# Another order for the start, the recurrence and the gate stage in a fused decoder layer on eight cores: x behind the weights, conv_half ahead of lru, centring from PSUM four blocks ahead

**Trace summary.** The page is one execution under the profiler, slowest core; times in us unless marked ns, Lnnn a source line. Parts: engine busy times, 40 slices in busy tenths (PEclk is TensorE's granted clock), DMA queues, the critical chain, the costliest instruction groups (busy, mean ns, idle before and its releaser), DMA issues.

```text
span 778.8 us, 11566 instructions; the slowest of 8 cores (763.5 to 778.8 us)
## 1 busy us (share of the span) xinstructions
PE 667.1 (86%) x3384; PEld 301.1 (39%) x3384; DVE 459.1 (59%) x583; ACT 384.3 (49%) x559; POOL 245.2 (31%) x254
## 2 busy tenths in 40 slices
PE   7657579997997997989989787588899999999982
PEld 3223234443443443433434333233444444444430
DVE  3152463878586675785767868666633564454453
ACT  3323525565564663663666576355624345434341
POOL 3342202436244353353354331455515000000000
PEclk9678779999999998998999999899999999999997
DMA  8960003534536435345373645641292652123111
GB/s 205 213 155 1 0 1 97 98 88 88 103 123 123 136 83 136 80 96 124 92 162 78 157 102 162 192 124 53 62 238 91 164 158 83 59 84 105 58 55 58
DMA packets 52284, 83.47 MB, mean 107 GB/s; under 512 B 9760, under 2 KB 31136, under 8 KB 51504
## 3 DMA queue, kind: packets, MB, share of 16 engines
q1 hardware_dynamic: 42176, 62.95, 27.0%
q0 software_dynamic: 10048, 19.78, 15.4%
HBM read 81.10 MB, written 30.24 MB: 143 GB/s over the span
## 4 chain that ended last, share of the span: by engine, by line
PE 47%; DVE 20%; issue 13%; ACT 12%; DMA 5%; POOL 1%; DVEq 1%; ACTq 0%; SPq 0%; POOLq 0%
PE psg L542 15%; PE psg L453 15%; PE psg L565 7%; DVE xb L960 6%; PE psg L517 3%; DMA ring<-w_in 3%; DVE xb L954 3%; DVE mixB L968 2%; ACT L700 2%; ACT th L700 2%; PE psg L576 2%; ACT bxb L686 2%; PE psg L477 2%; DMA xrow<-x_p 2%; DVE cvh L937 1%
## 5 line engine op out<-in xcount | busy, mean ns | idle before, releaser
L453 PE MATMUL psg<-uT,ring 128*128 128x512 bf16 x1024 | 256.5, 404 | 31.7 <-DMA ring<-w_in 12.2
L453 PEld LDWEIGHTS psg<-uT,ring 128*128 128x128 bf16 x1024 | 102.2, 102 | 169.3 <-issue 69.3
L1168 POOL TENSOR_TENSOR T<-maskb,w_sb 128x1152 bf16<-128x1152 bf16 x32 | 70.7, 2212 | 116.0 <-PE psg L486 114.3
L517 PE MATMUL psg<-uT,ring 128*128 128x512 bf16 x256 | 60.5, 386 | 17.7 <-DVE cvN L983 10.3
L1175 POOL TENSOR_TENSOR asq<-aa 128x512 f32<-128x512 f32 x32 | 35.7, 1116 | 122.0 <-ACT aa L724 122.0
L686 ACT ACTIVATE bxb<-psg 128x512 bf16<-128x512 f32 x32 | 42.1, 1325 | 51.8 <-PE psg L453 51.8
L486 PE MATMUL psg<-vI,T 128*128 128x512 bf16 x288 | 67.5, 378 | 0.0
L565 PE MATMUL psg<-wpg_sb,h1T 128*128 128x512 bf16 (+1 forms) x272 | 61.5, 379 | 2.3 <-ACT h1T L778 2.3
L928 DVE SCALAR_TENSOR_TENSOR vch<-th,psg 128x512 bf16<-128x512 f32 x32 | 21.9, 684 | 70.2 <-ACT th L700 70.2
L542 PE MATMUL psg<-wo_sb,mixB 128*128 128x512 bf16 x256 | 60.5, 379 | 0.0
L542 PE MATMUL psg<-wo_sb,cvN 128*128 128x512 bf16 x240 | 57.0, 379 | 0.0
(11 more groups left out here) (173 smaller groups left out, 1060.0 us busy)
## 6 DMA issues: line engine op xcount, KB each, us to landing
ring<-w_in POOLq DMA_DIRECT2D x40, 256.0 KB, 6.0
xrow<-x_p SPq DMA_DIRECT2D x16, 512.0 KB, 20.1
cscr<-stage SPq DMA_DIRECT2D x32, 256.0 KB
cvN<-cscr SPq DMA_DIRECT2D x8, 1024.0 KB, 11.2
cvh<-x_p SPq DMA_DIRECT2D x16, 512.0 KB, 4.6
y_p<-cvh SPq DMA_DIRECT2D x16, 512.0 KB, 3.5
vscr<-vch SPq DMA_DIRECT2D x8, 512.0 KB, 2.8
vI<-vscr SPq DMA_DIRECT2D x32, 128.0 KB
```

What stands on the lines that cost most here:

```text
L453: i = pe.matmul(ps[:], lhsT=w[:, kc * 128:(kc + 1) * 128], rhs=uT[:, kc, nt * TN:(nt + 1) * TN], start=(kc == 0), stop=(kc == 7))
L517: i = pe.matmul(ps[:].rearrange("p (n q) -> p n q", q=128), lhsT=slot_of(32 + c)[:, kc * 128:(kc + 1) * 128], rhs=uT[:, kc, :].rearrange(" ...
L1168: pool.tensor_tensor(out=T[i_ % 2][:].rearrange("p a (b c) -> p (a b) c", c=32), in0=maskb[:].unsqueeze(1).to_broadcast([128, 36, 32]), in ...
```

**Old kernel.**

| | us |
|---|---|
| runs: lowest, median | 774.38, 774.93 |
| the profiled execution, its time | 780.37 |
| its span, slowest core (7) | 778.8 |
| its fastest core (3) | 763.5 |
| busy on core 7: PE, DVE, ACT, POOL | 667.1, 459.1, 384.3, 245.2 |
| start of the units to the end of the gate stage, core 7 | 562 |
| mixed and embedding stage, core 7 | 217 |

**Computes.**

```python
def _layer(h, p, buf_a, buf_b, h0, ...):
    u = _rmsnorm(h, g_norm)
    z = u @ w_in.astype(u.dtype)
    a_val = z[..., :W_A]
    a_glu = z[..., W_A:2 * W_A]
    a_gate = z[..., 2 * W_A:3 * W_A]
    b_x = z[..., 3 * W_A:3 * W_A + W_B]
    b_gate = z[..., 3 * W_A + W_B:]
    v = a_val * jax.nn.sigmoid(a_glu)
    v, new_a = _causal_dwconv(v, buf_a, w_dw_a, b_dw_a)
    v = jax.nn.silu(_layernorm(v, ln_g, ln_b)) * jax.nn.silu(a_gate)
    xb, new_b = _causal_dwconv(b_x, buf_b, w_conv_b, b_conv_b)
    yb, h_last = _rglru(xb, h0, w_r, b_r, w_i, b_i, lam)
    yb = yb * jax.nn.silu(b_gate)
    mix = jnp.concatenate([v, yb], axis=-1) @ w_out.astype(u.dtype)
    h = h + mix
    pe = (p.astype(h.dtype) @ w_pe.astype(h.dtype)) * jax.nn.sigmoid(h @ w_pg.astype(h.dtype))
    h = h + pe
```

**Change tried.**

1. **Start.** SP holds x tile 2 until the fifth weight piece has landed and tile 3 until the sixth. POOL issues pieces 3 to 5 straight behind the roots of tile 0, pieces 6 and 7 behind the roots of blocks 4 to 7; the mask loads and the first two taps come later. The root is taken for each block by itself, and DVE normalises all blocks. Two of the four transposes of a unit stand ahead of bg, with their scaling, two behind it; tile 3 is done the same way in unit 2. lru(0) moves behind the normalisations.
2. **conv_half ahead of lru** on DVE in units 8, 12, 16, 20 and 28 to 31 (`HALF_FIRST`). `thg` of units 28 and 29 lives in the `th` buffers, and bg's tanh of 30 and 31 waits for a `mixB` two units older.
3. **Unit 31.** PE projects bg before `stats(31)`; ACT copies the mean behind bg's tanh; DVE subtracts and runs lru(29) behind bg_silu.
4. **Gate stage.** The mean stays in PSUM, in the two `psS` banks by turns, and `center` reads it there; the spread root goes into a bank of the ring, key ("es", r). Centres run four blocks ahead. On ACT `silu_ln(n-3)` comes before `silu_gate(n)`, with one copy in place of two for each group.

```diff
+HALF_FIRST = [len(LATE_AT[u]) > 0 or u >= 28 for u in range(NU)]
...
-        return thg[u % 2] if u < NU - 2 else th[u % 2]
+        return th[u % 2] if u in (NU - 4, NU - 3) else thg[u % 2]
...
                 if r == 0:
                     pe.wait_ge(v_rln, 1)
                     pe.wait_ge(d_esel, 16)
-                else:
-                    pe.wait_ge(a_nat, 2 * r)
-                pe.matmul(psS[0][:], lhsT=esel_sb[:, r, :], rhs=mean_i[:], start=True, stop=True)
-                pe.matmul(psS[1][:], lhsT=esel_sb[:, r, :], rhs=rstd_i[:], start=True, stop=True).then_inc(e_es, 1)
+                elif r >= 2:
+                    pe.wait_ge(v_sub, 8 * (r - 1))
+                pe.matmul(psS[r % 2][:], lhsT=esel_sb[:, r, :], rhs=mean_i[:], start=True, stop=True)
+                ps = bank(("es", r))
+                pe.matmul(ps[:], lhsT=esel_sb[:, r, :], rhs=rstd_i[:], start=True, stop=True).then_inc(e_es, 1)
...
                 for j, (c, nt) in enumerate(A1_AT[u]):
                     inproj(c, nt, ("av", c, nt), e_av)
                     inproj(8 + c, nt, ("ag", c, nt), e_ag)
                     if u < 4 and j == 0:
                         conv_b(u)
-                    if u == 2:
-                        turn_x(12 + 2 * j)
-                        turn_x(13 + 2 * j)
-                        if j == 1:
-                            turn_xs()
+                if u < 3:
+                    turn_x(4 * u + 4)
+                    turn_x(4 * u + 5)
                 for i_ in EARLY_AT[u]:
                     conv_a(i_)
                     if i_ == 1:
...
                     gates(u)
                 inproj(32 + u // 4, u % 4, ("bg", u), e_bg)
-                if u < 2:
-                    turn_x(4 * u + 4)
-                    turn_x(4 * u + 5)
+                if u == NU - 1:
+                    stats(NU - 1)
+                if u < 3:
+                    turn_x(4 * u + 6)
+                    turn_x(4 * u + 7)
+                if u == 2:
+                    turn_xs()
                 if BG_FIRST[u]:
                     gates(u)
-                if u < 2:
-                    turn_x(4 * u + 6)
-                    turn_x(4 * u + 7)
...
                 act.wait_ge(e_bg, u + 1)
-                if u >= NU - 2:
+                if u in (NU - 4, NU - 3):
                     act.wait_ge(v_v, NU)
+                elif u >= NU - 2:
+                    act.wait_ge(v_mixB, u - 3)
                 elif u >= 2:
...
             def spread_copy(r):
                 act.wait_ge(e_es, r + 1)
                 if r >= 2:
-                    act.wait_ge(v_sub, 8 * (r - 1))
                     act.wait_ge(p_mul, 8 * (r - 1))
-                act.activation(out=mnat[r % 2][:], in_=psS[0][:], func=AF.Copy).then_inc(a_nat, 1)
-                act.activation(out=rnat[r % 2][:], in_=psS[1][:], func=AF.Copy).then_inc(a_nat, 1)
+                act.activation(out=rnat[r % 2][:], in_=bank_of[("es", r)][:], func=AF.Copy).then_inc(a_nat, 1)
...
             for n in range(NU + 3):
-                if n < NU:
-                    silu_gate(n)
                 if n == 3:
                     spread_copy(0)
-                if n % 8 == 5 and n < 24:
-                    spread_copy(n // 8 + 1)
+                    silu_gate(3)
                 if 0 <= n - 3:
                     silu_ln(n - 3)
+                if n < NU and n != 3:
+                    silu_gate(n)
+                if n % 8 == 6 and n < 24:
+                    spread_copy(n // 8 + 1)
...
             def center(n):
                 r = n // 8
-                dve.wait_ge(a_nat, 2 * r + 1)
+                dve.wait_ge(e_es, r + 1)
                 if n == 0:
                     dve.wait_ge(d_cv, 16 * 8)
-                dve.tensor_tensor(out=cvN[:, n, :], in0=cvN[:, n, :], in1=mnat[r % 2][:], op=ALU.subtract).then_inc(v_sub, 1)
+                dve.tensor_tensor(out=cvN[:, n, :], in0=cvN[:, n, :], in1=psS[r % 2][:], op=ALU.subtract).then_inc(v_sub, 1)
...
                     xb_half(u)
-                if u == NU - 1:
-                    dve.wait_ge(a_msq, 1)
-                    dve.tensor_tensor(out=m2_i[:], in0=psS[1][:], in1=m2_i[:], op=ALU.subtract).then_inc(v_var, 1)
                 for j, (c, nt) in enumerate(A1_AT[u]):
                     glu(c, nt)
                     if u < 4 and j == 0:
                         xb_half(u)
-                    if u == 2:
-                        uT_scale(12 + 2 * j)
-                        uT_scale(13 + 2 * j)
-                        if j == 1:
-                            uT_scale_s()
-                if u < 2:
-                    for k in range(4 * u + 4, 4 * u + 7):
-                        pre_row(k)
-                if u >= 2:
+                    if u < 3:
+                        pre_row(4 * u + 4 + 2 * j)
+                        pre_row(4 * u + 5 + 2 * j)
+                if u < 3:
+                    uT_scale(4 * u + 4)
+                    uT_scale(4 * u + 5)
+                if u == 2:
+                    pre_row_s()
+                if HALF_FIRST[u]:
+                    for i_ in EARLY_AT[u]:
+                        conv_half(i_)
+                if 3 <= u < NU - 1:
                     lru(u - 2)
-                for i_ in EARLY_AT[u]:
-                    conv_half(i_)
+                if not HALF_FIRST[u]:
+                    for i_ in EARLY_AT[u]:
+                        conv_half(i_)
                 if not BG_FIRST[u]:
                     b_first(u)
+                if u == 2:
+                    lru(0)
                 bg_silu(u)
-                if u < 2:
-                    uT_scale(4 * u + 4)
-                    uT_scale(4 * u + 5)
+                if u < 3:
+                    uT_scale(4 * u + 6)
+                    uT_scale(4 * u + 7)
+                if u == 2:
+                    uT_scale_s()
+                if u == NU - 1:
+                    dve.wait_ge(a_msq, 1)
+                    dve.tensor_tensor(out=m2_i[:], in0=psS[1][:], in1=m2_i[:], op=ALU.subtract).then_inc(v_var, 1)
+                    lru(NU - 3)
                 if BG_FIRST[u]:
                     b_first(u)
-                if u < 2:
-                    uT_scale(4 * u + 6)
-                    uT_scale(4 * u + 7)
-                if u == 1:
-                    for k in range(12, 15):
-                        pre_row(k)
-                    pre_row_s()
                 for i_ in LATE_AT[u]:
                     conv_half(i_)
...
             center(0)
             center(1)
             lru(NU - 1)
+            center(2)
+            center(3)
             dve.wait_ge(v_stA, 8)
             dve.tensor_scalar(out=stA[:], in0=stA[:], scalar1=0.5, scalar2=None, op0=ALU.mult).then_inc(v_stA2, 1)
             for n in range(4, NU + 4):
-                if n - 2 < NU:
-                    center(n - 2)
+                if n < NU:
+                    center(n)
                 gated(n - 4)
             for s in range(19):
...
+            def root_x(k, R=128):
+
+                pool.wait_ge(a_sqx, k + 1)
+                pool.tensor_scalar(out=ssq[:R, k:k + 1], in0=ssq[:R, k:k + 1], scalar1=1.0 / D, scalar2=EPS, op0=ALU.mult,
                                    op1=ALU.add).then_inc(p_rs, 1)
-                pool.wait_ge(p_rs, done - 1)
+                pool.wait_ge(p_rs, 2 * k + 1)
                 pool.wait_ge(p_zero, 3)
-                pool.tensor_tensor(out=rstd[:R, k:k + n], in0=ssq[:R, k:k + n], in1=mhalf[:R, 0:1].to_broadcast([R, n]),
-                                   op=ALU.pow).then_inc(p_rs, 1)
+                pool.tensor_tensor(out=rstd[:R, k:k + 1], in0=ssq[:R, k:k + 1], in1=mhalf[:R, 0:1], op=ALU.pow).then_inc(p_rs, 1)
...
                     cast(2)
-            load_wri(0)
-            for n in range(3, RING):
+            for n in range(3, 6):
                 cast(n)
             pool.wait_ge(d_id, 16)
             pool.wait_ge(d_c2, 32)
             diag_b(0)
+            load_wri(0)
+            for k in range(4, 8):
+                root_x(k)
+            for n in range(6, RING):
+                cast(n)
             pool.dma_start(out=maskb[:], in_=mask).then_inc(d_mask, 16)
             pool.dma_start(out=w2_sb[:].rearrange("p a b -> p (a b)"), in_=w2).then_inc(d_mask, 16)
             pool.dma_start(out=blkb[:], in_=blk).then_inc(d_mask, 16)
             load_wri(1)
             diag_b(1)
-            pre_rows(1)
-            pool.wait_ge(d_mask, 48)
-            taps(0)
-            taps(1)
             for u in range(NU):
+                if u == 3:
+                    pool.wait_ge(d_mask, 48)
+                    taps(0)
+                    taps(1)
                 for i_ in EARLY_AT[u]:
                     if i_ + 2 < NU:
                         taps(i_ + 2)
                 square_a(u)
                 if u < 2:
-                    pre_rows(u + 2)
+                    for k in range(4 * u + 8, 4 * u + 12):
+                        root_x(k)
+                    if u == 1:
```

(3 more changed lines are left out.)

79 lines of the change are left out of this document (30 added, 49 removed).

**Estimate beforehand.** PE works 667.1 of 778.8 us, so only its idle time can be won. Core 0, slowest afterwards: 768.1 - 10.4 - 9.3 - 14 = 734.4, 736 with 1.6 outside the span, then 733 for the median; range 720 to 748.

**Effect.** The edit saved 4.9% of the run time.

The changed kernel takes **737.0 us** (median of 4 runs, 735.4 to 737.9) where the kernel before takes 774.8: a ratio of 0.9511, 95% interval 0.9490 to 0.9533. The prediction was 733, range 720 to 748. The profiled execution took 735.4; its slowest core is core 4 (733.9), not core 0 (730.0); core 7, which had been slowest, is at 730.6. Beside the experiments the kernel before took 772 to 779 us, so they are compared by their ratio to it and by stretches of the traces.

What follows compares the result with a forecast made beforehand.

Steps and rivals of the forecast that it cites:

- Start: Start to unit 3: earlier weight pieces and rearranged blocks remove waits, -17.6 us on core 7, -10.4 on core 0.
- Rival B: Start: weights come no earlier with x held back; core 0 loses 3 to 5, 737 us; chance 0.10.
- Units 8 to 20: Units 8, 12, 16, 20: conv_half first removes `cvh` waits and slow stretches, -23.9 us core 7, -9.3 core 0.
- in its other two units a weight piece comes 3.2 us late; the change leaves that: Core 0, two of the four units: 3.2 us lateness of a weight piece was taken to stay.
- rival C: Four units: bg_silu behind lru comes late, PE stops for a bank, 2 to 3 us each; +9, 742; chance 0.08.
- End of the loop: Units 28 to 31: gates(31) ends at about 468 instead of 475.1, root of the deviation 5.6 us forward.
- Gate stage: Gate blocks: -4 us at the long wait, -10 from the quicker pace; -14 together with the part before.
- hidden: Gate stage: the ring bank taken by a spread, held about 1.5 us at four places, was to cost nothing.
- four ahead it is covered: Gate stage: centres four ahead cover a block's way, so two gates take 3.45 us instead of 4.36.
- rival D: Gate stage stays at 4.36 us a pair, silu_ln ahead of silu_gate or centre stretched; +10, 743; chance 0.08.
- PSUM operand: Gate stage: the centre reading the mean from PSUM was to take 0.69 us instead of 0.95.
- Rival F: Whole kernel: PE without breaks is granted a lower clock, 799 us at 0.88; chance 0.03.

Runs made afterwards that it cites:

- e1: The changed kernel without SP's two waits, so x tiles 1 to 3 are issued in one go as before: ratio 0.9558.
- e8: The kernel before with only SP's two waits of the change, holding back x tiles 2 and 3: ratio 0.9886.
- e2: The changed kernel with lru ahead of conv_half again in units 8, 12, 16 and 20: 749.6 us, ratio 0.9711.
- e6: The changed kernel with only the first spread root in the second statistics bank instead of a ring bank: 732.7 us, ratio 0.9475.
- e9: The changed kernel with the gate stage of before, except silu_ln ahead of silu_gate on ACT: 727.2 us, ratio 0.9369.
- e10: The changed kernel with silu_gate ahead of silu_ln on ACT again from block 8 on: 765.7 us, ratio 0.9849.
- e5: The changed kernel with centres two blocks ahead again, mean still in PSUM: 732.5 us, ratio 0.9476.

**Why the prediction came out as it did.**

**Start.** Right in sum, its marks within 2 us, and bx(3)'s slow stretch too. The working gave the removed ring waits to x being held back; e1 and e8 show that this is one of two ways to the same time, each worth 8 to 9 us alone. Rival B is out: the pieces did land earlier, piece 3 on core 7 at 29.9 us for 36.0.

**Units 8 to 20.** The mechanism held (e2). The missed step is "in its other two units a weight piece comes 3.2 us late; the change leaves that". On core 0 these waits at units 16 and 20 were not there after (13.9 us each for 18.0), while core 4 had one:

```profile
264.89 3.57 PE L448 MATMUL psg<-uT,ring 128*128 128x512 bf16 x8 [4.14 <-DMA ring<-w_in]
```

So core 0 was sized at -9.3 and won 15.4. Two things stand behind this. One is a landing that varies (on core 7 of the changed kernel 3.7 us at the least and 6.2 in the median for the same 256 KB): the piece of unit 16 took 7.5 us on core 4 and 3.6 to 5.1 on the other seven, and POOL issues it 3.7 us into the unit both before and after. The other is the order itself. These ring waits stand in units 8, 12, 16, 20 and 24 of every trace. Summed over units 16 and 20 and the eight cores they are 26.3 us before, 26.0 in e8 and 32.8 in e2, the three kernels with lru first, and 9.0 to 20.5 in the eleven with conv_half first. So the change does not leave them; why the pieces land sooner there is not shown. The slack of 2 us for bg_silu sufficed; rival C did not occur.

**End of the loop.** About 7 us were forecast (475.1 to 468), 5.4 measured: the wait for `xbh` ahead of gates(31), 2.68 us on core 7, was not in the sum.

**Gate stage.** Forecast with the part before it -14, measured -7 to -9. On core 7 the end of the long wait came 2.2 us earlier after the start of unit 28, where 4 were forecast, and the rest of the stage behind it is 4.8 shorter, where 10 were. Two steps failed. That the bank which the spread takes from the ring is "hidden" was wrong, and so was its ground: in the trace of before gate 4 ran ahead of the stall, and the one at 493.88 was gate 5. With the bank gone gate 4 waits too and runs slow: 3.0 us in e6. And 4.5 of the 10.3 us of waits for `cvN` stayed on core 7, all within three gates of a spread; in e9, with both spreads in the statistics banks, 0.2 are left. And "four ahead it is covered" named the wrong cause of the pace, which came out at 3.45 all the same. Its cause was the order on ACT, which the prediction mentions only as a danger, in rival D (e9, e10); the lead of four costs 2.0 us (e5). The PSUM operand did what was forecast, 677 ns at its mean for 947. The Trainium skill (SBUF — State Buffer, "SBUF: two separate sides") has a DVE instruction with two SBUF inputs and a GpSimd instruction that reads SBUF shut each other out for a whole instruction; the trace agrees, as the centre that reads PSUM took 671 to 684 ns each time on core 7, and the one with two SBUF inputs up to 1497 before. It was not needed for the pace, and what it is worth by itself is small as far as the runs show: in e9, where the centre stretches to 1380 ns, DVE held PE back by some 0.5 us in eight gates. e9 has the shorter stage, as it keeps gate 4 ahead of the stall and has almost no wait behind a spread, and that in spite of its stretches at a clock of 0.81. A stage with the mean in PSUM and no root in the ring was not tried.

Rival D's sign appeared in part: the first mixing matmul on core 7 stands at 513.6, not near 507, yet neither of its two causes occurred, as the pace was 3.45 and the centre 0.68.

**The number.** 733 for 737.0: too much from the end of the loop and the gate stage (5 us), too little from the units (6) and the start (2), and 2 us in stretches that the forecast left alone, left core 0 at 730.0 for 734.4; and the slowest core came to be another, 4, with a late piece. That 733 and 737.0 lie so near is in part luck, since these errors happened to cancel. Rival F is out: the granted means of the cores, 0.940 to 0.957 before, are 0.958 to 0.963.
